# The fourth tile of x in halves ahead of two weight halves, and another division of top-k rounds around a halo softmax

## The chip, the cores and the metric

The kernel runs on all 8 cores of one Trainium2 chip. Each core has a TensorE (PE, matmuls), a VectorE (DVE), a ScalarE (ACT), a GpSimd (POOL) and a SyncE (SP) that issues most loads; 16 DMA engines per core move the data. The metric is the device time in microseconds (us) of the slowest core, the median of several executions. All cores run the same program, each on its own 128 of the 1024 tokens, with the keys computed for all of them.

## What is computed

One decoder layer on x (1 x 1024 x 1024, float32): an RMS norm, one combined projection, an indexed sparse attention with the 256 best keys of each query, a short gated convolution, gates, and a convolutional feed-forward network, then a final norm. Cut to what matters here:

```
xn   = RMSNorm(h)                      # needs the sum of squares of x over its 1024 channels
P    = xn @ W_in                       # q | k | v | idx_q | idx_k | idx_w | conv | gates
dots = idx_q . idx_k ; score = sum_h relu(dots) * idx_w ; causal
top  = top_k(score, 256)               # per query
A    = softmax(q . k[top]) @ v[top]
...
h    = h + (g_a * A + g_c * Cv) @ W_o
h    = h + W_down(silu(gate) * val), [gate|val] = dwconv3(RMSNorm(h) @ W_up)
```

A width-3 causal convolution in the feed-forward part needs the two tokens ahead of a core's own 128. These two halo tokens go through the attention as well, with a separate small softmax (16 rows: 2 tokens x 8 heads).

## The kernel before

**The start.** x arrives as 8 tiles of 128 channels x 1024 tokens, x0 to x7. The weights of the first two products, `ik` (index keys and one value head) and `("k", 0)` (the first pair of key heads), are chunks `C_IK` and `C_KEY[0]`, each of 8 blocks of 128 x 128 (one per tile of x), loaded in halves of 4 blocks. SP issues the loads in one queue, `load_half`, `load_x` and `load_chunk`. A tile of x with a number below `HALVED_X` is loaded, and then worked on, in halves of 512 tokens (the very first half of x0 in two quarters).

Matmuls in float32 accuracy are made of three products of high and low parts. So each tile of x goes through two steps: ScalarE writes `xg_hi = gain * x` in a rounded type (L970), and VectorE writes `xg_lo = gain * x - xg_hi` (L1468). The weight halves go the same way: ScalarE's `hi_half` (L951), VectorE's `lo_half` (L1443). TensorE then does, for each tile k, six matmuls for `ik` and six for `("k", 0)` (L554, L555, L556 in `three`), 12 x 512 columns per tile, waiting with `gained_lo` for each half or tile.

For the norm, ScalarE squares each tile (`square`, L965) in between, and VectorE adds the squares up in place (`add_square`, L1462), seven additions, each counted in `square_sum`. After the eight tiles TensorE does the first index-query chunk (L564), then `token_squares` (L616), which waits for all seven additions and sums over partitions. Ahead of the last additions VectorE writes `xo`, the core's own tokens with gain (L1478), which the index-query chunks need. Further on come the other index-query chunks, the index dots, and the scores on VectorE.

**The top-k and the halo.** VectorE finds the 256 best scores in 32 rounds of two instructions, `MAX8` (L1548) and `MATCH_REPLACE8` (L1549), each waiting for the one before. `topk_rounds(first, last)` runs some of them; the other steps of VectorE are put between by hand. After round 13 come the ranks of the halo's keys (`mcol`), then more rounds, then the steps of the halo's softmax:

1. VectorE adds the mask to the halo's logits `hl`, which TensorE makes (L778), takes their maximum (L1600, L1593);
2. ScalarE's exponential (L1128), which stands in its order behind the copy `co_f` of the first convolution output (L1120) and needs a table load;
3. VectorE's reciprocal of the sums (L1604);
4. ScalarE's scaling by it (L1124), which stands behind a weight cast (L944);
5. TensorE's transposes (L786), in front of the value products for all tokens (L554 to L556, 128 x 448);
6. ScalarE's high part (L1131) and VectorE's low part `hpt_lo` (L1607) of the result.

Each engine runs its instructions in the order written; semaphores make one wait for another.

Of the kernel before, what the change touches and what calls it, by code (L numbers as in the profile page):

```python
# [25 lines left out]
DT = D // P  # L26
# [54 lines left out]

DOWN_PARTS = {"dn_a": slice(0, HALF), "dn_b": slice(HALF, HALF + 256), "dn_c": slice(HALF + 256, D)}
LAST_DOWN = 4
HALVED_X = 3
EARLY_TILES = DOWN_PARTS["dn_c"].start // P
EARLY_DOWN = 6

# [108 lines left out]
def build(nc, xT, gain_dram, iw_dram, wts, consts, cbias_dram, hbias_dram, gfin_dram, out_dram, hs_dram, rr_dram):  # L196
# [134 lines left out]
    with ctx:  # L331
# [104 lines left out]
        def input_loads(d):  # L436

            return HALVES if d < HALVED_X else [slice(0, S)]

# [34 lines left out]
        def _(sp):  # L474
# [7 lines left out]
            def load_half(c, n):  # L482
                s, b = SLOT[c], HALF_BLOCKS[n]
                sp.dma_start(w_raw[s][:, b].rearrange("p a b -> p (a b)"),
                             wts[c][:, b.start * P:b.stop * P]).then_inc(early_loaded[c, n], 16)

            def load_x(d):
                for n, cols in enumerate(input_loads(d)):
                    sp.dma_start(x_in[:, d, cols], xT[d][:, cols]).then_inc(x_loaded[d, n], 16)  # L489
# [3 lines left out]
            load_half(C_KEY[0], 0)  # L493
            load_x(1)
            load_x(2)
            load_half(C_IK, 1)
            load_half(C_KEY[0], 1)
            for d in range(3, DT):
                load_x(d)
            sp.dma_start(iw_raw[:].rearrange("p a b -> p (a b)"), iw_dram).then_inc(iw_in, 16)  # L500
            for p in range(HT):
# [433 lines left out]
        def _(act):  # L935
# [31 lines left out]
            for d in range(DT):  # L967
                for cols in input_steps(d):
                    wait_x(act, d, cols)
                    A.activation(xg_hi[:, d, cols], x_in[:, d, cols], ACT.Copy,  # L970
                                 scale=gain[:, d:d + 1]).then_inc(gained_hi, 1)
                if d == 0:
                    hi_half(C_KEY[0], 0)
                if d == 2:
                    hi_half(C_IK, 1)
                    hi_half(C_KEY[0], 1)
                if d >= 3:
                    square(d - 3)
            act.wait_ge(iw_in, 16)
            A.copy(iw_st[:, :, 0:ROW], iw_raw[:]).then_inc(iw_hi_done, 1)  # L980
            for d in range(DT - 3, DT):
                square(d)

            wait_output(act, "ik")
# [434 lines left out]
        def _(dve):  # L1419
# [44 lines left out]
            for d in range(DT):  # L1464
                for cols in input_steps(d):
                    gained += 1
                    dve.wait_ge(gained_hi, gained)
                    V.scalar_tensor_tensor(xg_lo[:, d, cols], x_in[:, d, cols], gain[:, d:d + 1],  # L1468
                                           xg_hi[:, d, cols].bitcast(f32),
                                           ALU.mult, ALU.subtract).then_inc(gained_lo, 1)  # L1470
                if d == 0:
                    lo_half(C_KEY[0], 0)
                if d == 2:
                    lo_half(C_IK, 1)
                    lo_half(C_KEY[0], 1)
                if d >= 4:
                    add_square(d - 3)
            V.tensor_tensor(xo[:], x_in[:, :, OWN:S], gain[:].unsqueeze(2).to_broadcast([P, DT, NT]),  # L1478
                            ALU.mult).then_inc(xo_done, 1)
            for d in range(DT - 3, DT):  # L1480
                add_square(d)

            dve.wait_ge(ik_hi_done, 1)
# [101 lines left out]
            for a, rows in enumerate((slice(0, HD), slice(HD, P))):  # L1585
                V.tensor_copy(diagonal[rows, a::2, LOW_ROW:LOW_ROW + HQ:NH],
                              q_lo[rows, :, 0:2]).then_inc(q_blocks_done, 1)
            topk_rounds(13, 17)

            def masked_max(name, dst, src, mask, m):  # L1590

# [7 lines left out]

            step(hmask_done, V.tensor_tensor(hmask[0:HQ], hmask[0:HQ], psum("hl")[LOW_ROW:LOW_ROW + HQ], ALU.add))  # L1600
            masked_max("hl", hp[0:HQ], psum("hl")[0:HQ], hmask[0:HQ], negmax[0:HQ, NH:NH + 1])
            topk_rounds(17, 19)
            dve.wait_ge(hexp_done, 1)
            step(hrecip_done, V.reciprocal(recips[0:HQ, NH:NH + 1], sums[0:HQ, NH:NH + 1]))  # L1604
            topk_rounds(19, 20)
            dve.wait_ge(hpt_hi_done, 1)
            V.tensor_tensor(hpt_lo[:].rearrange("p t q h -> p (t q h)"), psum("hpt")[:, 0:P],  # L1607
                            hpt_hi[:].rearrange("p t q h -> p (t q h)").bitcast(f32),
# [232 lines left out]
```

## Time and profile before

| | us |
|---|---|
| median of 3 runs (lowest, highest) | 360.26 (359.85, 360.34) |
| the profiled execution | 359.8 |
| its span on the slowest core (core 4) | 357.9 |
| spans of the eight cores | 356.6 to 357.9 |
| TensorE busy | 347.0, 97% |
| VectorE busy | 281.0, 79% |
| ScalarE busy | 157.6, 44% |
| GpSimd busy | 106.1, 30% |

The span runs from the first to the last instruction of a core; the device time has 1.9 us more around it. TensorE's granted clock is in its upper level in all of the 40 slices of the span (core 4: 0.999 of full speed in the mean). The profile's page is of core 4; the other cores' rows are named as theirs. "xg" is x times gain, "pair" any of the four pairs of accumulator banks, "hp" the halo's probabilities.

### The profile page before, as it was taken

What the parts mean: (1) busy time and instruction counts of PE and PEld (TensorE: products, weight loads), DVE (VectorE), ACT (ScalarE), POOL (GpSimd) and SP (SyncE); (2) the same over time, 40 slices, a digit from 0 to 9 for tenths busy, and PEclk for the clock granted to TensorE, in tenths of its full rate; (3) what the DMA queues carried; (4) which work ended last, traced back from release to release, by engine and by line L of the source; (5) the groups of instructions that cost most, each with busy time, mean ns of one, the idle gap of its engine ahead of it and who ended that gap; (6) DMA issues with size and microseconds to landing.
All of it is one profiled execution on the core that took longest, in us unless ns stands there. A gap on an engine that the chain in (4) does not pass through costs nothing.

```text
span 357.9 us, 6309 instructions; the slowest of 8 cores (356.6 to 357.9 us)
## 1 busy us (share of the span) xinstructions
PE 347.0 (97%) x2498; PEld 321.6 (90%) x2498; DVE 281.0 (79%) x519; ACT 157.6 (44%) x242; POOL 106.1 (30%) x89
## 2 busy tenths in 40 slices
PE   8899999999999999999999999999999999999993
PEld 7688867789999998999988999999999999999983
DVE  2699689999999998999848884315777887886964
ACT  4796564532573227200488871133101122316932
POOL 0000102699799907700480000023002222220000
PEclk9999999999999999999999999999999999999999
DMA  7995430376999944033369425899999999679921
GB/s 157 349 328 180 144 118 3 117 224 196 293 298 335 324 191 171 2 117 117 119 197 297 136 80 161 241 341 327 309 312 326 347 333 329 212 211 274 318 80 60
DMA packets 23845, 77.61 MB, mean 217 GB/s; under 512 B 2812, under 2 KB 4612, under 8 KB 23688
## 3 DMA queue, kind: packets, MB, share of 16 engines
q1 hardware_dynamic: 22340, 73.78, 65.1%
q10 hardware_dynamic: 1476, 3.43, 3.3%
q8 instruction: 20, 0.33, 0.5%
q14 instruction: 9, 0.07, 0.1%
HBM read 74.29 MB, written 0.54 MB: 209 GB/s over the span
## 4 chain that ended last, share of the span: by engine, by line
PE 59%; DVE 28%; ACT 4%; DMA 3%; issue 2%; POOL 2%; SPq 1%; DVEq 0%; ACTq 0%; POOLq 0%
PE pair L564 32%; PE pair L554 7%; PE pair L555 7%; PE pair L556 7%; DVE score L1549 7%; DVE top L1548 7%; DMA x_in<-xT_dram 3%; DVE score L1535 3%; DVE rank_out L1564 2%; DVE tie_out L1568 2%; DVE rank_out L1566 2%; PE pair L831 2%; POOL v_st L1394 2%; PE pair L818 1%; SPq L489 1%
## 5 line engine op out<-in xcount | busy, mean ns | idle before, releaser
L564 PE MATMUL pair<-hg,w_raw 128*128 128x130 f32 x704 | 79.1, 274 | 0.0
L564 PEld LDWEIGHTS pair<-hg,w_raw 128*128 128x128 f32 x704 | 78.9, 190 | 0.0
L564 PE MATMUL pair<-xo,w_raw 128*128 128x130 f32 (+1 forms) x576 | 67.2, 276 | 0.5 <-ACT v_st L1149 0.5
L564 PEld LDWEIGHTS pair<-xo,w_raw 128*128 128x128 f32 x576 | 65.8, 191 | 1.3 <-ACT v_st L1149 1.0
L433 POOL TENSOR_TENSOR w_lo<-w_raw,w_hi 128x1024 fp32r<-128x1024 f32 x10 | 23.6, 2366 | 66.3 <-ACT w_hi L944 66.3
L1548 DVE MAX8 top<-score 128x8 f32<-128x1024 f32 x32 | 39.3, 1227 | 1.0
L1549 DVE MATCH_REPLACE8 score<-top,score 128x1024 f32<-128x1024 f32 x32 | 38.7, 1209 | 0.0
L554 PE MATMUL pair<-xg,w_hi 128*128 128x512 f32 (+1 forms) x81 | 32.4, 400 | 2.1 <-DVE w_lo L1443 1.2
L555 PE MATMUL pair<-xg,w_hi 128*128 128x512 f32 (+1 forms) x81 | 31.4, 387 | 0.0
L556 PE MATMUL pair<-xg,w_lo 128*128 128x512 f32 (+1 forms) x81 | 31.4, 387 | 0.0
L944 ACT CAST w_hi<-w_raw 128x1024 fp32r<-128x1024 f32 x29 | 29.5, 1047 | 2.8 <-DMA w_raw<-wts_dram 2.8
L1224 ACT ACTIVATE sg<-y 128x256 f32<-128x256 f32 x11 | 4.6, 417 | 57.6 <-DVE y L1715 57.6
L1708 DVE TENSOR_SCALAR y<-upm,const 128x128 f32<-128x128 f32 x44 | 23.5, 576 | 0.8
L433 DVE TENSOR_TENSOR w_lo<-w_raw,w_hi 128x1024 fp32r<-128x1024 f32 x19 | 22.1, 1218 | 2.5 <-ACT w_hi L944 2.4
L554 PE MATMUL pair<-w_hi,xg 128*128 128x448 f32 x64 | 23.5, 367 | 0.0
L555 PE MATMUL pair<-w_lo,xg 128*128 128x448 f32 x64 | 23.4, 365 | 0.0
L556 PE MATMUL pair<-w_hi,xg 128*128 128x448 f32 x64 | 23.4, 365 | 0.0
L554 PEld LDWEIGHTS pair<-xg,w_hi 128*128 128x128 f32 x81 | 15.2, 188 | 8.2 <-DVE xg L1468 1.9
L554 PE MATMUL pair<-w_hi,u_hi 128*128 128x256 f32 (+1 forms) x66 | 21.2, 321 | 0.1
L555 PE MATMUL pair<-w_lo,u_hi 128*128 128x256 f32 (+1 forms) x66 | 21.1, 320 | 0.0
L556 PE MATMUL pair<-w_hi,u_lo 128*128 128x256 f32 (+1 forms) x66 | 21.0, 317 | 0.0
L1148 ACT ACTIVATE v_f<-pair,rr 128x448 f32<-128x448 f32 x8 | 5.1, 635 | 30.0 <-PE pair L556 27.7
(252 smaller groups left out, 644.2 us busy)
## 6 DMA issues: line engine op xcount, KB each, us to landing
w_raw<-wts_dram SPq DMA_DIRECT2D x125, 512.0 KB, 8.0
x_in<-xT_dram SPq DMA_DIRECT2D x5, 512.0 KB, 10.7
k_st<-k_lo ACTq DMA_DIRECT2D x8, 256.0 KB, 5.8
x_in<-xT_dram SPq DMA_DIRECT2D x6, 256.0 KB, 7.9
w_raw<-wts_dram SPq DMA_DIRECT2D x4, 256.0 KB, 7.4
s_bc<-hs_dram ACTq DMA_DIRECT2D x1, 1024.0 KB, 4.2
x_res<-xT_dram SPq DMA_DIRECT2D x8, 65.0 KB, 3.3
cbias<-cbias_dram SPq DMA_DIRECT2D x1, 512.0 KB, 17.1
```

The source lines that it names most:

```text
L433: who.tensor_tensor(w_lo[s][:], w_raw[s][:], w_hi[s][:].bitcast(f32), ALU.subtract).then_inc(w_lo_done[lo_engine(c)], 1)
L554: T.matmul(out, a_hi, b_hi, start=first, stop=False)
L555: T.matmul(out, a_hi, b_lo, start=False, stop=False)
L556: return T.matmul(out, a_lo, b_hi, start=False, stop=last)
L564: last = T.matmul(out, w_raw[s][:, first_block + k], x[:, k, cols], start=k == 0, stop=k == blocks - 1)
L831: last = T.matmul(psum(name)[:, a * HALF:a * HALF + 2 * NQ], v_st[:, t, 2 * p + a].rearrange("p x d -> p (x d)"), pt[:, p % 2, t, a].rearr ...
L944: A.copy(w_hi[SLOT[n]][:], w_raw[SLOT[n]][:]).then_inc(w_hi_done, 1)
L1394: G.tensor_tensor(v_st[:, t, 0:VH, 1], by_head(v_f[t % 2][:]), v_st[:, t, 0:VH, 0].bitcast(f32), ALU.subtract).then_inc(v_lo_done, 1)
L1535: V.scalar_tensor_tensor(score[:], rel[:, hh % 2], iw_tok[:, hh:hh + 1], cbias[:] if hh == 0 else score[:], ALU.mult, ALU.add))
L1548: step(topk_step, V.max(top8[:], score[:]))
L1549: step(topk_step, V.match_replace(score[:], top8[:], score[:], TAKEN))
L1708: V.tensor_scalar(dst[:, m], src[:, m, 2:NQ], tap(m, 2), None, ALU.mult).then_inc(tap2_done, 1)
```

## The change

`HALVED_X` goes from 3 to 4: the fourth tile, x3, is loaded and worked on in halves. Its load is issued ahead of the second halves of the two early weight chunks, and ScalarE and VectorE treat it ahead of them too. The squares and their additions begin one tile later. And the rounds around the halo's softmax are divided otherwise: 13 to 16, 16 to 18, 18 to 20 in place of 13 to 17, 17 to 19, 19 to 20. The work in all is the same.

```diff
-HALVED_X = 3
+HALVED_X = 4
...
             load_x(2)
+            load_x(3)
             load_half(C_IK, 1)
             load_half(C_KEY[0], 1)
-            for d in range(3, DT):
+            for d in range(4, DT):
                 load_x(d)
...
-                if d == 2:
+                if d == 3:
                     hi_half(C_IK, 1)
                     hi_half(C_KEY[0], 1)
-                if d >= 3:
-                    square(d - 3)
+                if d >= 4:
+                    square(d - 4)
...
-            for d in range(DT - 3, DT):
+            for d in range(DT - 4, DT):
                 square(d)
...
-                if d >= 4:
-                    add_square(d - 3)
+                if d >= 5:
+                    add_square(d - 4)
...
-            topk_rounds(13, 17)
+            topk_rounds(13, 16)
...
-            topk_rounds(17, 19)
+            topk_rounds(16, 18)
             dve.wait_ge(hexp_done, 1)
             step(hrecip_done, V.reciprocal(recips[0:HQ, NH:NH + 1], sums[0:HQ, NH:NH + 1]))
-            topk_rounds(19, 20)
+            topk_rounds(18, 20)
```

VectorE at the start, from the low parts of the second weight halves to the last additions of squares, before:

```order
L1443 TENSOR_TENSOR w_lo_76<-w_raw_61,w_hi_88 128x512
L1468 SCALAR_TENSOR_TENSOR xg<-x_in,gain,xg 128x1024 x2
L1462 TENSOR_TENSOR sq<-sq 128x1024
L1468 SCALAR_TENSOR_TENSOR xg<-x_in,gain,xg 128x1024
L1462 TENSOR_TENSOR sq<-sq 128x1024
L1468 SCALAR_TENSOR_TENSOR xg<-x_in,gain,xg 128x1024
L1462 TENSOR_TENSOR sq<-sq 128x1024
L1468 SCALAR_TENSOR_TENSOR xg<-x_in,gain,xg 128x1024
L1462 TENSOR_TENSOR sq<-sq 128x1024
L1478 TENSOR_TENSOR xo<-x_in,gain 128x1056
L1462 TENSOR_TENSOR sq<-sq 128x1024 x3
```

and now (all line numbers behind the new line are one higher):

```order
L1469 SCALAR_TENSOR_TENSOR xg<-x_in,gain,xg 128x512 x6
L1444 TENSOR_TENSOR w_lo_75<-w_raw_59,w_hi_87 128x512
L1444 TENSOR_TENSOR w_lo_76<-w_raw_61,w_hi_88 128x512
L1469 SCALAR_TENSOR_TENSOR xg<-x_in,gain,xg 128x1024 x2
L1463 TENSOR_TENSOR sq<-sq 128x1024
L1469 SCALAR_TENSOR_TENSOR xg<-x_in,gain,xg 128x1024
L1463 TENSOR_TENSOR sq<-sq 128x1024
L1469 SCALAR_TENSOR_TENSOR xg<-x_in,gain,xg 128x1024
L1463 TENSOR_TENSOR sq<-sq 128x1024
L1479 TENSOR_TENSOR xo<-x_in,gain 128x1056
L1463 TENSOR_TENSOR sq<-sq 128x1024 x4
```

The first two whole tiles are now x4 and x5 instead of x3 and x4; the halves of x3 went ahead of the weight halves (six in a row, where there were four), and one addition more stands behind `xo`.

VectorE from the last step of the ranks (`qb`) to the halo's mask, before:

```order
L1586 COPY qb<-q_lo 64x4x2 x2
L1548 MAX top_156<-score 128x8
L1549 MATCH_REPLACE score<-top_156,score 128x1024
L1548 MAX top_156<-score 128x8
L1549 MATCH_REPLACE score<-top_156,score 128x1024
L1548 MAX top_156<-score 128x8
L1549 MATCH_REPLACE score<-top_156,score 128x1024
L1548 MAX top_156<-score 128x8
L1549 MATCH_REPLACE score<-top_156,score 128x1024
L1600 TENSOR_TENSOR hmask<-hmask,pair 16x1024
L1593 ISA hp,negmax<-pair,hmask 16x1024
L1593 ISA negmax 16x1
```

and now:

```order
L1587 COPY qb<-q_lo 64x4x2 x2
L1549 MAX top_156<-score 128x8
L1550 MATCH_REPLACE score<-top_156,score 128x1024
L1549 MAX top_156<-score 128x8
L1550 MATCH_REPLACE score<-top_156,score 128x1024
L1549 MAX top_156<-score 128x8
L1550 MATCH_REPLACE score<-top_156,score 128x1024
L1601 TENSOR_TENSOR hmask<-hmask,pair 16x1024
L1594 ISA hp,negmax<-pair,hmask 16x1024
L1594 ISA negmax 16x1
```

The mask and the maximum stand one round further ahead. Two rounds follow up to the reciprocal, as before; behind the reciprocal there are two rounds up to `hpt_lo`, where there was one.

## Rows read from the trace of the kernel before

**Rows 1.** The page, busy time of each engine, share of the span, instructions
```profile
PE 347.0 (97%) x2498; PEld 321.6 (90%) x2498; DVE 281.0 (79%) x519; ACT 157.6 (44%) x242; POOL 106.1 (30%) x89
```

**Rows 2.** Timeline, TensorE, core 4: start us, duration us, line, operation [idle before]
```profile
17.35 0.39 PE L556 MATMUL pair<-xg,w_lo 128*128 128x512 f32 x1
18.20 0.50 PE L554 MATMUL pair<-xg,w_hi 128*128 128x512 f32 x1 [0.46 <-DVE xg L1468]
...
33.73 1.85 PE L616 MATMUL pair<-ones,sq 128*128 128x1 f32 x16
```

**Rows 3.** Timeline, ScalarE, core 4, halves of x1 and x2, then x3, x4
```profile
10.43 2.75 ACT L970 ACTIVATE xg<-x_in,gain 128x512 fp32r<-128x512 f32 x4 [1.09 <-DMA x_in<-xT_dram]
...
15.67 1.15 ACT L970 ACTIVATE xg<-x_in,gain 128x1024 fp32r<-128x1024 f32 x1 [1.23 <-DMA x_in<-xT_dram]
...
17.67 1.13 ACT L970 ACTIVATE xg<-x_in,gain 128x1024 fp32r<-128x1024 f32 x1
```

**Rows 4.** Timeline, TensorE, core 4, around the halo's transposes
```profile
125.35 3.97 PE L778 MATMUL pair<-k_st,qb 128*128 128x512 f32 x16
...
132.73 7.33 PE L564 MATMUL pair<-cv,w_raw 128*128 128x130 f32 x64
140.84 0.64 PE L786 MATMUL pair<-const,hp 16*128 16x16 f32 x8 [0.78 <-ACT hp L1124]
```

**Rows 5.** Timeline, VectorE, core 4, low part of x4 and last three additions
```profile
18.84 1.28 DVE L1468 SCALAR_TENSOR_TENSOR xg<-x_in,gain,xg 128x1024 fp32r<-128x1024 f32 x1 [0.70 <-ACT xg L970]
...
29.84 3.74 DVE L1462 TENSOR_TENSOR sq<-sq 128x1024 f32<-128x1024 f32 x3
```

**Rows 6.** Tile x_in, core 4: issues of x3 and x4, their landing times
```profile
L489 SPq DMA_DIRECT2D x_in<-xT_dram x2: 598/654/711, 6.4 to 7.0; - x2
...
DMA to landing us min/median/max: 9.3/9.7/10.1
```

**Rows 7.** Tile w_raw, core 4: issue of the last weight half, its landing time
```profile
L484 SPq DMA_DIRECT2D w_raw<-wts_dram x1: 711/711/711, 5.6 to 5.6; - x1
...
DMA to landing us min/median/max: 8.2/8.2/8.2
```

**Rows 8.** Tile x_in, core 0: issues of x3 and x4, their landing times
```profile
L489 SPq DMA_DIRECT2D x_in<-xT_dram x2: 432/554/676, 6.1 to 6.8; - x2
...
DMA to landing us min/median/max: 9.8/10.4/10.9
```

**Rows 9.** Timeline, VectorE, core 4, the halo's mask, reciprocal and low part
```profile
131.81 1.21 DVE L1600 TENSOR_TENSOR hmask<-hmask,pair 16x1024 f32<-16x1024 f32 x1
...
139.36 0.15 DVE L1604 RECIPROCAL recips<-sums 16x1 f32<-16x1 f32 x1
...
143.43 0.29 DVE L1607 TENSOR_TENSOR hpt_lo<-pair,hpt_hi 128x128 fp32r<-128x128 f32 x1 [1.33 <-ACT hpt_hi L1131]
```

**Rows 10.** Timeline, VectorE, core 7, the halo's mask and reciprocal
```profile
130.15 1.21 DVE L1600 TENSOR_TENSOR hmask<-hmask,pair 16x1024 f32<-16x1024 f32 x1 [0.33 <-PE pair L778]
...
138.44 0.15 DVE L1604 RECIPROCAL recips<-sums 16x1 f32<-16x1 f32 x1 [0.78 <-ACT hp L1128]
```

**Rows 11.** Timeline, ScalarE, core 4, convolution copy, exponential's end, cast, scaling
```profile
134.72 0.38 ACT L1120 COPY co_f<-pair 128x260 f32<-128x260 f32 x1 [0.23 <-PE pair L564]
...
137.47 0.18 ACT L1128 ACTIVATION_READ_ACCUMULATOR hp<-hp,negmax 16x1 f32 x1
...
137.81 1.04 ACT L944 CAST w_hi<-w_raw 128x1024 fp32r<-128x1024 f32 x1
139.54 1.15 ACT L1124 ACTIVATE hp<-hp,recips 16x1024 f32<-16x1024 f32 x1 [0.69 <-DVE recips L1604]
```

**Rows 12.** Timeline, TensorE, core 0, the halo's transposes
```profile
140.85 0.64 PE L786 MATMUL pair<-const,hp 16*128 16x16 f32 x8 [0.52 <-ACT hp L1124]
```

**Rows 13.** Timeline, VectorE, core 4, the first head's maximum behind the top-k
```profile
181.66 1.23 DVE L1593 CUSTOM_DVE_ANT_0 probs<-pair,score 128x1024 f32<-128x1024 f32 x1 [4.24 <-PE pair L809]
```

**Rows 14.** The cores' spans and granted clock, core 0
```profile
core 0: 357.8 us, clock 0.996
```

More of the change, by code:

```diff
@@ L1472, in _ @@
                     lo_half(C_KEY[0], 0)
-                if d == 2:
+                if d == 3:
                     lo_half(C_IK, 1)
                     lo_half(C_KEY[0], 1)
-                if d >= 4:
-                    add_square(d - 3)
+                if d >= 5:
+                    add_square(d - 4)
             V.tensor_tensor(xo[:], x_in[:, :, OWN:S], gain[:].unsqueeze(2).to_broadcast([P, DT, NT]),
                             ALU.mult).then_inc(xo_done, 1)
-            for d in range(DT - 3, DT):
+            for d in range(DT - 4, DT):
                 add_square(d)
```

## The prediction

> **What bounds the kernel now.** I read the page's busy shares first, then the waits of TensorE, then the order of time of TensorE, ScalarE and VectorE around the two places that the change touches, and the landing times of the loads of x. TensorE is busy for 347.0 of 357.9 us [rows 1]. So the kernel is TensorE's row of matmuls and the few holes in it, and an edit is worth what it takes out of a hole, provided that no other hole opens behind it.
>
> The change aims at two holes. The first is at 18.20 us: the matmuls on the fourth tile of x start 0.85 us after the one before, where the pace is 0.23 us, so 0.62 us are lost [rows 2]. They wait for the low part of that tile, which VectorE makes after ScalarE's high part, which waits 1.23 us for a load [rows 3]. The second is at 140.84 us: TensorE waits 0.78 us for the halo's probabilities, which ScalarE scales [rows 4].
>
> I also looked for what comes due next behind the first hole. At 33.73 us TensorE sums the squares of x over channels and needs all seven additions of VectorE; VectorE starts its last three at 29.84 and ends them at 29.84 + 3.74 = 33.58 [rows 2, 5]. TensorE comes there 0.15 us after VectorE is done. This slack is far smaller than the 0.62 us that the first hole holds.
>
> **Part 1, the fourth tile (x3, counting from x0).** The queue takes x3 in two halves ahead of the two second weight halves, so 512 KB of data leave its way. x3 and x4 were issued at 6.4 and 7.0 us and took 9.3 and 10.1 us, thus landed at 15.7 and 17.1 [rows 6]. The last weight half landed at 5.6 + 8.2 = 13.8 us [rows 7], and the first half of x1 at about 10.4, when ScalarE began on it [rows 3]: five more halves in 3.4 us, 0.69 us each. So x3's halves land at about 13.1 and 13.8, and the two weight halves at about 14.5 and 15.2. ScalarE and VectorE have both halves of x3 ready by about 15.5 and the weight halves before 17, and TensorE wants x3 at 17.35 + 0.23 = 17.58. The first hole closes: -0.62 us at that place.
>
> Nothing is moved ahead of x4, and nothing is taken from ahead of it: 14 halves' worth of bytes lie in front of or in it as before. So I let it land at 17.1 as before. What changes is ScalarE's turn. Before, x4 was done in the shadow of x3: ScalarE began x3 at 15.67, did one square, and began x4 at 17.67, its pace of 2.00 us for a pair [rows 3]. VectorE's part on a tile starts 1.17 us after ScalarE's (17.67 to 18.84), and from 18.84 it runs 12 operations without a gap (four low parts, seven additions, xo) to 33.58, which is 14.74 us, or 1.23 each [rows 3, 5]. Now the additions begin one tile later, so between the low parts of x4 and x5 VectorE has nothing to do: the bubble of 0.70 us in front of x4 [rows 5] comes again in front of x5. The chain is: x4 lands 17.1, ScalarE begins x5 2.00 later, VectorE's low part of x5 starts 1.17 after that, at 20.27, and 11 operations remain: 11 x 1.23 = 13.5, so the last addition ends at 33.8. Before it was 33.58. In a formula that holds for each core: the end moves by the distance from x3's to x4's landing, less 1.24 us. On core 4 that is 1.4 - 1.24 = +0.2; on core 0, where x3 landed at 6.1 + 9.8 = 15.9 and x4 at 6.8 + 10.9 = 17.7, it is 1.8 - 1.24 = +0.6 [rows 6, 8]. TensorE, early by 0.62 us, is at the token sums at 33.1 and stands there until about 33.85. **The start is worth nothing: about +0.1 us on core 4 (its 0.15 of slack takes some), +0.5 on core 0.**
>
> Bounds for the unknown, x4's landing: it can't be much later than before, since its bytes are no more; and at the pace of halves, 0.69 us, instead of the 1.85 us that the whole x3 took behind the last half (13.8 to 15.7), it would come 0.45 us earlier. I take 0.1 to 0.2 earlier, near to the whole loads' row, as x4 itself stays whole. This makes the start worth -0.3 to +0.1 us on core 4 and +0.1 to +0.5 on core 0.
>
> The pace of whole loads here is 524 KB in 1.4 us, 374 GB/s [rows 6]. The Trainium skill, page "DMA: Bandwidth & Descriptors", section "Specifications", puts a core's share of HBM at about 358 GB/s; by that rule only bytes count, x4 lands as late as before, and the start comes out at the upper ends, +0.1 and +0.5. By the pace of halves it would come out at the lower ends.
>
> Further effects, all under cover: TensorE's weight halves are needed at 20.3 us and made by 17; xo is ready at about 29 and needed at 31.3; the weight chunks whose places come free with the first two products are fetched 0.6 us earlier, to the good. SP issues one DMA more, 0.4 to 0.7 us of a queue whose loads wait 8 to 10 us for their data anyway. From 33.85 to 140 TensorE shows no hole, so the shift of the start is carried along by it, and by VectorE's score loop, which begins on TensorE's products.
>
> **Part 2, the rounds.** One round fewer ahead of the halo's mask. On core 4 VectorE starts the mask at 131.81, its rounds being the cause, while the logits were done at 125.35 + 3.97 = 129.32 [rows 4, 9]. One round earlier is 129.2, just before the logits; so the mask now waits for TensorE and starts at about 129.45. A core that was in this position before is core 7: there the mask waits 0.33 us for the logits [rows 10]. From the mask to the reciprocal 7.55 us pass, of which two rounds now as before (139.36 - 131.81) [rows 9]: VectorE is ready at 137.0. But the exponential doesn't move: it stands on ScalarE behind the copy at 134.72 and a table load, and ends at 137.47 + 0.18 = 137.65 [rows 11]. So the reciprocal goes from 139.36 to about 137.75. Core 7 again shows this state: its reciprocal waits 0.78 us for the exponential [rows 10].
>
> ScalarE has a weight cast from 137.81 to 138.85 in front of the scaling [rows 11], so the scaling goes from 139.54 to 138.85, not further, and ends at 140.0. TensorE followed 0.15 us after its end (139.54 + 1.15 = 140.69, start 140.84), now 140.15; its own work ends at 132.73 + 7.33 = 140.06 [rows 4, 11]. **Worth -0.7 us on core 4.** On core 0 the hole is 0.52 [rows 12]: -0.5. On core 7 there was no hole to fill: its reciprocal was already early.
>
> The last subtraction of the halo waits 1.33 us for ScalarE and starts at 143.43 [rows 9]; ScalarE's copy there hangs on GpSimd's products, which don't move. With two rounds instead of one between, VectorE is at it at 137.9 + 5.15 = 143.05, still early, and the number of rounds in all is the same. So the top-k ends when it did, and behind it VectorE waits 4.24 us for TensorE [rows 13]: 0.7 us less of that is no harm. Behind 141 us TensorE's few holes hang on chains that start from its own products, so the gain reaches the end.
>
> **Sum.** Core 4: 357.9 + 0.1 - 0.7 = 357.3. Core 0: 357.8 [rows 14] + 0.5 - 0.5 = 357.8. The metric is the slowest core. With x4 0.1 to 0.2 us earlier than before, core 0 gives 357.6 and core 4 less; which core has the wide distance between x3 and x4 changes from execution to execution. I take 357.5, thus 0.4 us less than before. The profiled execution took 359.8 (1.9 us around its span), so it would be 359.4; the median of the three runs is 360.26, 0.46 above the profiled one, and with the same 0.4 us off it gives **359.9 us**.
>
> **Rivals.**
> (a) *The start counts.* x4 lands at the pace of halves, and the additions end early enough to pass on -0.3 us or more; in the limit TensorE's whole 0.62 us comes through. For it: x3's neighbours landed at 0.69 us each. Against: seven additions and 1.2 us each stand between, and only x4 at 16.3 would let all of it pass. Time: -0.3 - 0.7 = -1.0, in the limit -1.3, so 359.3 to 358.9. Chance 0.2.
> (b) *The halo's part doesn't do what it says.* The mask waits for the logits longer than 0.14 us, or something else on ScalarE stands before the scaling, and TensorE starts the transposes as late as before: the time is that of the start alone, +0.1 to +0.5 on the slowest, 360.4. Against it: core 7's rows. Chance 0.12.
> (c) *Slower.* TensorE's wait at the token sums grows by more than the halo gives back. The price is the distance from x3 to x4 less 1.24 us; on a core with a hole of 0.78 it decides from a distance of 2.0 us, for 0.2% from 2.7, and on a core without a halo hole from 2.0 for the same. Core 0 has 1.8 [rows 8]. 2.7 us would give 361.0. Chance 0.06.
> The forecast itself, a gain of 0 to 0.8 us, has 0.62.
>
> **Numbers.** This kernel's time can be told from no change at about 0.2%, or 0.7 us. The forecast lies within it but for its lower edge (0.02). Faster by more: (a) and that edge, 0.22. Slower by more: (c) and the worst of (b), 0.08. Within: 0.70. The range leaves out the limit of (a) and the far end of (c): 359.1 to 360.6.
>
> **What would show it.** Right: no wait of TensorE on the fourth tile; a new wait of TensorE on VectorE's additions, at about 33.1 us, of some 0.7 us; VectorE's bubble of 0.7 us in front of x5; the reciprocal 1.6 us earlier and waiting for the exponential; the scaling straight behind the weight cast; the wait of 0.78 us at the transposes below 0.15. Wrong: the token sums starting before 33.4 us on core 4's like (then (a)), x4 landing more than 0.4 us from where it did, or the scaling still behind the reciprocal (then (b)).

## The result, and the profile after

The changed kernel is slower. Its median is 363.26 us (362.14 to 364.35, six runs), that of the kernel before, run beside it, 360.3 us; the ratio is 1.0081 with a 95% interval of 1.0054 to 1.0109. The forecast was 359.9 us. The profiled execution took 363.64 us, of which the span of the slowest core (core 2) is 361.3. In some executions of either kernel the cores of a die run at a lower granted clock for most of the span and take some 20 us or more longer; such executions are left out of every ratio and median of spans, and such cores of every count.

The cores of the kernel after, with the mean granted clock of TensorE; before they stood between 356.6 and 357.9 us:

```profile
core 0: 358.2 us, clock 0.997
core 1: 359.1 us, clock 0.993
core 2: 361.3 us, clock 0.995
core 3: 357.9 us, clock 0.998
core 4: 359.7 us, clock 0.993
core 5: 359.6 us, clock 0.991
core 6: 357.3 us, clock 0.997
core 7: 361.0 us, clock 0.989
```

Three cores (0, 3, 6) are about where the forecast had them (357.3 to 357.8), the other five are 1.3 to 3.5 us above it. The program is the same on all of them, so the first question is what these five have that the three don't.

The page of the kernel after, the row of busy time, which answers to [rows 1]. TensorE has the same 2498 matmuls and is busy 2.8 us longer (core 2 here, core 4 before), so its work itself has become longer, apart from any waiting:

```profile
PE 349.8 (97%) x2498; PEld 323.7 (90%) x2498; DVE 281.3 (78%) x520; ACT 157.7 (44%) x243; POOL 106.0 (29%) x89
```

TensorE's timeline on core 2 of the kernel after, around the token sums (start us, duration us, line, operation, idle before), which answers to the last of [rows 2]:

```profile
32.03 1.95 PE L565 MATMUL pair<-xo,w_raw 128*128 128x130 f32 x16
35.20 2.15 PE L617 MATMUL pair<-ones,sq 128*128 128x1 f32 x16 [1.22 <-DVE sq L1463]
37.21 3.48 PE L565 MATMUL pair<-xo,w_raw 128*128 128x130 f32 x16
```

and on core 0:

```profile
32.06 1.95 PE L565 MATMUL pair<-xo,w_raw 128*128 128x130 f32 x16
35.23 1.95 PE L617 MATMUL pair<-ones,sq 128*128 128x1 f32 x16 [1.22 <-DVE sq L1463]
37.04 2.03 PE L565 MATMUL pair<-xo,w_raw 128*128 128x130 f32 x16
```

Up to the token sums the two cores are alike to 0.03 us, with the same new wait of 1.22 us for the last addition of squares. Behind it the same 16 matmuls take 3.48 us on core 2 and 2.03 on core 0. The windows of core 2 say why (us of window, busy time of PE, PEld, DVE, ACT, POOL with their instructions, granted clock, DMA share, GB/s):

```profile
36.00:37.00 1.00, 1.00 (x11) 1.00 (x10) 0.97 (x2) 0.40 (x1) 0.00 (x0) 0.90 0.41 119
37.00:38.00 1.00, 1.00 (x5) 1.00 (x6) 0.81 (x2) 0.33 (x1) 0.00 (x0) 0.50 0.02 8
...
39.00:40.00 1.00, 1.00 (x7) 1.00 (x6) 0.85 (x5) 0.00 (x0) 0.00 (x0) 0.50 0.00 0
40.00:41.00 1.00, 1.00 (x9) 0.99 (x9) 0.03 (x1) 0.27 (x1) 0.00 (x0) 0.90 0.00 0
```

Core 0 of the kernel after, the same stretch:

```profile
36.00:40.00 4.00, 4.00 (x37) 3.99 (x36) 2.62 (x8) 3.00 (x5) 0.00 (x0) 1.00 0.01 3
```

Core 7 of the kernel after:

```profile
36.00:40.00 4.00, 4.00 (x20) 4.00 (x20) 2.02 (x7) 1.73 (x3) 0.00 (x0) 0.50 0.01 4
40.00:44.00 4.00, 4.00 (x26) 3.87 (x26) 1.48 (x4) 1.32 (x2) 0.00 (x0) 0.67 0.37 131
```

Core 4 of the kernel before:

```profile
36.00:40.00 4.00, 4.00 (x38) 3.99 (x37) 2.48 (x11) 2.62 (x5) 0.00 (x0) 1.00 0.43 158
```

The granted clock falls to its lower level, 1.2 GHz, for a stretch behind the wait. TensorE is busy all through it, but does half as much: 20 matmuls in four microseconds on core 7, 37 on core 0. Cores 1, 2, 4 and 5 lose about 1.6 us so, core 7 twice that, and cores 0, 3, 6 nothing. The Trainium skill, page "TensorE: Matmul & The Clock Gate", section "What's actually happening", says that the throttled clock is the default and activity releases it. The rows here agree: the clock is at 1.00 ahead of the wait, and the stretch at 0.50 comes only behind it.

A ledger by stages places all of it. The numbers are means over the eight cores, between the start of the token sums, of the first index dots, and of the halo's transposes:

| stage, us | before | after | change |
|---|---|---|---|
| start of the span to token sums | 33.80 | 34.67 | +0.87 |
| token sums to index dots | 9.33 | 10.63 | +1.30 |
| index dots to halo's transposes | 97.55 | 97.19 | -0.36 |
| transposes to the end | 216.85 | 216.77 | -0.08 |
| span | 357.52 | 359.26 | +1.74 |

Core by core, the second stage is 9.41 to 9.43 us on cores 0, 3 and 6, 11.02 to 11.06 on cores 1, 2, 4 and 5, and 12.63 on core 7. So it comes in steps of 1.6 us.

VectorE on core 2 of the kernel after, which answers to [rows 5]: the low parts of x4 and x5, and the last four additions:

```profile
19.62 1.28 DVE L1469 SCALAR_TENSOR_TENSOR xg<-x_in,gain,xg 128x1024 fp32r<-128x1024 f32 x1 [1.68 <-ACT xg L971]
21.60 1.28 DVE L1469 SCALAR_TENSOR_TENSOR xg<-x_in,gain,xg 128x1024 fp32r<-128x1024 f32 x1 [0.70 <-ACT xg L971]
...
30.15 5.00 DVE L1463 TENSOR_TENSOR sq<-sq 128x1024 f32<-128x1024 f32 x4
```

The bubble of 0.70 us in front of x5 is there, as forecast, and the additions end at 35.15. ScalarE on the same core shows where this began: x4, waited for 1.22 us, at 18.43, which is 17.67 + 0.76 by [rows 3]:

```profile
18.43 1.15 ACT L971 ACTIVATE xg<-x_in,gain 128x1024 fp32r<-128x1024 f32 x1 [1.22 <-DMA x_in<-xT_dram]
```

The halo's part on core 0 of the kernel after, which answers to [rows 4, 9, 11]. VectorE's timeline, mask and reciprocal:

```profile
131.05 1.21 DVE L1601 TENSOR_TENSOR hmask<-hmask,pair 16x1024 f32<-16x1024 f32 x1 [2.96 <-PE pair L779]
...
139.35 0.15 DVE L1605 RECIPROCAL recips<-sums 16x1 f32<-16x1 f32 x1 [0.78 <-ACT hp L1129]
```

ScalarE's cast and scaling:

```profile
139.41 1.04 ACT L945 CAST w_hi<-w_raw 128x1024 fp32r<-128x1024 f32 x1
140.35 1.15 ACT L1125 ACTIVATE hp<-hp,recips 16x1024 f32<-16x1024 f32 x1
```

TensorE, the convolution's products and the transposes:

```profile
134.32 7.33 PE L565 MATMUL pair<-cv,w_raw 128*128 128x130 f32 x64
141.64 0.63 PE L787 MATMUL pair<-const,hp 16*128 16x16 f32 x8
```

The mask waits for TensorE, the reciprocal for the exponential, the scaling stands straight behind the cast, and TensorE has no wait at the transposes on any core.

### The profile page after: what moved, and what is told of

It reads as the page before. It is cut to its first block, busy times and chain, and to the rows that moved or that the text cites. A ratio compares the mean times of both kernels' runs of the same rounds, so it can differ in the third digit from the quotient of the medians.

```text
span 361.3 us, 6312 instructions; the slowest of 8 cores (357.3 to 361.3 us)
## 1 busy us (share of the span) xinstructions
PE 349.8 (97%) x2498; PEld 323.7 (90%) x2498; DVE 281.3 (78%) x520; ACT 157.7 (44%) x243; POOL 106.0 (29%) x89
## 4 chain that ended last, share of the span: by engine, by line
PE 79%; DMA 7%; DVE 6%; ACT 3%; issue 2%; SPq 2%; POOL 2%; DVEq 0%; ACTq 0%; POOLq 0%
PE pair L565 42%; PE pair L555 9%; PE pair L556 9%; PE pair L557 9%; DMA w_raw<-wts_dram 4%; DMA x_in<-xT_dram 3%; DVE sq L1463 2%; PE pair L683 2%; PE pair L832 2%; POOL v_st L1395 2%; SPq L489 1%; DVE xg L1469 1%; PE pair L779 1%; PE pair L819 1%; ACT v_f L1149 1%
## 5 line engine op out<-in xcount | busy, mean ns | idle before, releaser
L565 PE MATMUL pair<-xo,w_raw 128*128 128x130 f32 (+1 forms) x576 | 68.8, 280 | 0.8 <-DMA w_raw<-wts_dram 0.7
L565 PEld LDWEIGHTS pair<-xo,w_raw 128*128 128x128 f32 x576 | 67.5, 194 | 1.6 <-DMA w_raw<-wts_dram 0.9
L557 PEld LDWEIGHTS pair<-xg,w_lo 128*128 128x128 f32 x81 | 15.2, 188 | 3.2
## 6 DMA issues: line engine op xcount, KB each, us to landing
x_in<-xT_dram SPq DMA_DIRECT2D x4, 512.0 KB, 12.6
```

The lines of the kernel that those rows point to most:

```text
L557: return T.matmul(out, a_lo, b_hi, start=False, stop=last)
L565: last = T.matmul(out, w_raw[s][:, first_block + k], x[:, k, cols], start=k == 0, stop=k == blocks - 1)
```

## The experiments

Theory T: the loss is TensorE's idle time ahead of the token sums and, above all, the fall of its granted clock behind it. Rival R1: the rounds do it. Rival R2: the other order of the loads does it by itself. Rival R3: the clock falls by chance, whatever the kernel. The comparisons ran on other chips than the first measurement; the median of the kernel before was 361.57, 361.28 and 361.71 us on the first three of them. A second measure is used beside the ratio: the median of all cores' spans over a kernel's runs, which doesn't hang on the worst core.

**The rounds alone.** The start as in the kernel before.

```diff
-HALVED_X = 4
+HALVED_X = 3
```

> The kernel before with the new division of rounds alone (13-16, 16-18, 18-20); x3 is loaded whole as before. Theory A (the loss of the changed kernel comes from TensorE's wait at the token sums, behind which its granted clock falls to half for 3 to 6 us on some cores; the halo's part is a gain): 0.4 to 0.7 us faster than before, about 359.7; no wait at the transposes, the reciprocal waiting for the exponential, granted clock 0.996 or more on every core. Theory C (the rounds cost something later, in the attention): slower than before by 0.5 us or more, with the clock unchanged.

Measured: ratio 1.000 (0.996 to 1.004), median of the cores' spans 357.7 against 358.3, so -0.6 us. No core has a fall at 34 to 43 us. So the rounds bring the cores' spans down by about what the forecast's -0.7 and -0.5 said, but in the time of the slowest core the expected gain of 0.4 to 0.7 us doesn't show, though the interval has room for it. As the cause of the loss, R1 is out. The slowest core of the profiled execution (core 0, 362.1) lost its time at two places. TensorE waited 1.81 us for x3, with its clock at 0.50 from 22 to 24 us behind it, ahead of all that the rounds touch; and it waited 1.37 us for a weight load at 127.78 us, just ahead of the halo's steps. Such waits for a weight load, of 0.2 to 1.6 us at 122 to 128 us, stand on six of the 86 cores profiled with the new rounds and on none of the 24 with the old, too few to say whether the rounds have a part in them.

**The fourth tile alone.** The rounds as in the kernel before.

```diff
-            topk_rounds(13, 16)
+            topk_rounds(13, 17)
...
-            topk_rounds(16, 18)
+            topk_rounds(17, 19)
...
-            topk_rounds(18, 20)
+            topk_rounds(19, 20)
```

> The x3 part alone: x3 in halves ahead of the second weight halves, squares and additions one tile later, rounds divided as before. Theory A: TensorE waits 1.1 to 1.2 us at the token sums, its clock is granted at half for some us on about half the cores, and the slowest core is one of those: 3 to 4 us slower than before, 363 to 364.5. Theory B (the hole itself and later loads make the loss, the clock is incidental): slower by no more than 1.5 us on cores with the clock down as on those without. Theory C: about as before, 360.3.

Measured: ratio 1.0041 (1.0012 to 1.0071), median of the cores' spans 359.9 against 358.3, +1.6 us. In the profiled execution the clock fell behind the token sums on all eight cores, each after a wait of 1.0 to 1.2 us.

The loss belongs to this part. The run says more: the two parts don't add. TensorE starts the halo's transposes 97.0 us behind the index dots on all eight cores here, with the old rounds, where before it was 97.8 on five cores. So the rounds have nothing left to gain once the fourth tile is changed. The last section has the rows that show how.

**Fillers in the wait.** Ten matmuls on the warm-up tile, with results that nothing reads, ahead of the wait at the token sums.

```diff
+                for n in range(FILLERS):
+                    T.matmul(psum("ssq")[:, HALF:HALF + 2 * NQ], warm[:, 0:P], warm[:], start=True, stop=True)
                 pe.wait_ge(square_sum, SUMS)
```

> The changed kernel with ten matmuls of 128x260 on a constant tile, whose results nobody reads, right before TensorE's wait for the additions of squares: they fill about 1.3 us of its 1.2 us wait and move nothing else. Theory A: the wait in the records is gone or below 0.3 us, the clock is at 0.996 or more on all cores, and the time is that of the cores of the changed kernel whose clock didn't fall: 359.6 to 360.4. Theory B: 362 or more as the changed kernel, since loads and additions are as late as there.

Measured: ratio 1.003 (0.9993 to 1.0068), median of the cores' spans 358.4 against 358.3, where the fourth tile alone had 359.9. TensorE's timeline on core 2 with the fillers:

```profile
34.69 1.43 PE L617 MATMUL pair<-warm 128*128 128x260 f32 x10
36.14 1.95 PE L620 MATMUL pair<-ones,sq 128*128 128x1 f32 x16
```

The window behind them on the same core:

```profile
36.00:40.00 4.00, 3.98 (x36) 3.86 (x35) 2.73 (x5) 3.14 (x4) 0.66 (x2) 1.00 0.18 59
```

TensorE comes to the token sums no earlier than before, the squares are as late as in the changed kernel, but the clock stays at 1.00 on all eight cores in this stretch. That speaks for T against a fall by chance, and against the loads' order as the direct cause of the fall. It isn't a repair that is worth much by the time: the fillers last as long as the wait, and the ratio itself is not told apart from 1. The time that T expected (359.6 to 360.4 us) was missed, at 362.9. Over the repeated runs 45% of the cores' mean granted clocks are below 0.9955; it is 36% in the kernel before on the same chip and 88% with the fourth tile alone. So most of the surplus is gone, and what is left of it stays open.

**Squares at their old places.** The changed kernel with the squares and additions where they were.

```diff
-                if d >= 4:
-                    square(d - 4)
+                if d >= 3:
+                    square(d - 3)
...
-            for d in range(DT - 4, DT):
+            for d in range(DT - 3, DT):
                 square(d)
...
-                if d >= 5:
-                    add_square(d - 4)
+                if d >= 4:
+                    add_square(d - 3)
...
-            for d in range(DT - 4, DT):
+            for d in range(DT - 3, DT):
                 add_square(d)
```

> The changed kernel with the squares and their additions at their old places (first square behind x3, first addition behind x4): the bubble of VectorE ahead of x5 is filled. Theory A: the last addition ends 0.75 us earlier, TensorE waits 0.3 to 0.5 us at the token sums, the clock holds, 359.3 to 360.0. If the wait of 0.4 us is enough for the clock to fall: 362 or more. Theory B: 0.75 us less than the changed kernel, 362.5.

Measured: ratio 0.9987 (0.9961 to 1.0014), median of the cores' spans 358.05 against 358.3. The wait is 0.2 to 0.45 us. Even so the clock fell on cores 0, 2 and 3; cores 2 and 5 have the same wait and differ. TensorE's timeline on core 2:

```profile
34.08 1.95 PE L617 MATMUL pair<-ones,sq 128*128 128x1 f32 x16 [0.41 <-DVE sq L1463]
35.89 2.52 PE L565 MATMUL pair<-xo,w_raw 128*128 128x130 f32 x16
```

and on core 5:

```profile
35.02 1.95 PE L617 MATMUL pair<-ones,sq 128*128 128x1 f32 x16 [0.41 <-DVE sq L1463]
36.83 2.03 PE L565 MATMUL pair<-xo,w_raw 128*128 128x130 f32 x16
```

So R2, the loads by themselves, is out as well: they stand in the new order here, and most of the loss is gone. And a short wait can be enough.

**The changed kernel again, on another chip.**

> The changed kernel as it is, on the chip of the next three, whose kernel before is the same. Theory A (the clock falls behind the wait at the token sums): wait of 1.1 to 1.2 us there on all cores, half clock from about 36 to 40 us on more than half of them, the median of all cores' spans 0.7 to 1.2 us above that of before. Theory B (loads and additions alone): the same spans on cores with and without the fall.

Measured: ratio 1.0052 (1.0033 to 1.0071), median of the cores' spans 359.3 against 357.8, +1.5. The clock fell on cores 0, 1, 4, 6 and 7, on two of them for the double length. The result is not one of a single chip.

**Squares at their old places and four fillers.**

> The changed kernel with the squares and additions at their old places and four matmuls of 128x260 on a constant tile ahead of the token sums, for the 0.2 to 0.5 us of wait that are left. Theory A: no fall of the clock between 34 and 42 us on any core, the median of the cores' spans 0.5 to 1.0 us below before, and better than with the squares alone, where 3 of 8 cores still fell. Theory B: the same as with the squares alone.

Measured: ratio 0.9983 (0.9964 to 1.0002), median of the cores' spans 356.9 against 357.8, -0.9. No wait at the token sums and no fall behind them on any core. The closed hole (0.62) and the halo's part (0.6) together would be -1.2; this version has most of it.

**The token sums one index-query chunk later.** The squares stay late. The order list in `schedule` is changed to match.

```diff
-            four_pairs("iq", C_IQ, [token_squares, index_weights, small_transposes])
+            def squares_and_weights():
+                token_squares()
+                index_weights()
+            four_pairs("iq", C_IQ, [lambda: None, squares_and_weights, small_transposes])
```

> The changed kernel with the token sums one index-query chunk (1.8 us of matmuls) later in TensorE's order; squares and additions stay late. Theory A: TensorE has work where it waited, the wait of 1.2 us is gone, no fall of the clock there, and the 0.6 us of the closed first hole come through: median of the cores' spans 1.0 to 1.4 us below before (halo's 0.6 included), unless the reciprocal roots, now 1.5 us later, make TensorE wait at the small transposes. Theory B: the late additions still set the time through the norm's chain, no better than 0.6 us below before.

Measured: ratio 0.9986 (0.996 to 1.0011), median of the cores' spans 356.95 against 357.8, -0.85. TensorE on its core 4: real work fills the place, and a wait of 0.59 us appears at the small transposes, which need the token sums' outcome:

```profile
31.20 3.73 PE L565 MATMUL pair<-xo,w_raw 128*128 128x130 f32 x32
34.77 1.84 PE L617 MATMUL pair<-ones,sq 128*128 128x1 f32 x16
...
40.16 0.23 PE L640 MATMUL pair<-const,iw_T 8*128 8x8 f32 x1 [0.59 <-DVE iw_T L1506]
```

No core's clock fell at 34 to 42 us. Waits of 0.5 to 0.6 us at this other place did not bring a fall up to 48 us on any of the seven cores that had them.

**The fourth tile early, but whole.** `load_x(3)` stays ahead of the two second weight halves, in one piece of 1024 tokens.

```diff
-HALVED_X = 4
+HALVED_X = 3
```

> The changed kernel but x3 loaded and worked on whole, at its new place ahead of the second weight halves. Tells why x4 landed 0.6 us later than before. If the two-part load costs the queue: x4 at about 17.2 us in the mean of the cores and the wait at the token sums 0.6 to 0.8 us. If it is the start as a whole or the chip: x4 at 17.9 and the wait 1.1 to 1.2 as in the changed kernel. TensorE would find x3 ready at about 16.5, ahead of 17.6, in either case.

Measured: ratio 1.0057 (1.0037 to 1.0076), median of the cores' spans 359.05 against 357.8. x4 landed at 17.3 to 19.1 us, mean 17.7, like in the changed kernel (17.2 to 18.4, mean 17.9), and the clock fell on six cores. The halving is neither the cause of the loss nor of x4's landing.

**Late squares in the kernel before.** Nothing else is changed: the loads, the halves and the rounds are those of before. This takes the suspected cause by itself.

```diff
-                if d >= 3:
-                    square(d - 3)
+                if d >= 4:
+                    square(d - 4)
...
-            for d in range(DT - 3, DT):
+            for d in range(DT - 4, DT):
                 square(d)
...
-                if d >= 4:
-                    add_square(d - 3)
+                if d >= 5:
+                    add_square(d - 4)
...
-            for d in range(DT - 3, DT):
+            for d in range(DT - 4, DT):
                 add_square(d)
```

> The kernel before with one thing changed: each square and each addition one tile later (first square behind x4, first addition behind x5); loads, halves and rounds as before. If the late additions make the wait at the token sums (theory A), the last addition ends about 0.7 to 0.8 us later than before, TensorE waits 0.5 to 0.7 us there though the first hole is open as before, the clock falls on some of the cores (with a wait of 0.4 it fell on 3 of 8), and the median of the cores' spans is 0.6 to 1.8 us above before. If the earlier x3 is needed for the loss: same as before within 0.2 us.

Measured: ratio 1.0034 (1.0001 to 1.0067), median of the cores' spans 358.6 against 357.8, +0.8. The clock fell behind the token sums on cores 1, 3, 5 and 6. Cores 0 and 7 had no wait there and no fall. TensorE's timeline on core 5:

```profile
34.18 1.95 PE L616 MATMUL pair<-ones,sq 128*128 128x1 f32 x16 [0.21 <-DVE sq L1462]
35.99 3.02 PE L564 MATMUL pair<-xo,w_raw 128*128 128x130 f32 x16
```

The window behind it:

```profile
36.00:40.00 4.00, 4.00 (x24) 3.89 (x24) 1.67 (x7) 2.41 (x5) 0.00 (x0) 0.60 0.02 2
```

A wait of 0.21 us was followed by a loss of 1.6 us, in the kernel before with one edit that moves no load and takes no work away or adds any. This is the strongest single support for T, by the cores' rows more than by the time, whose interval only just leaves out 1.

**Versions to beat both.** First the token sums one chunk later together with the squares at their old places:

> The changed kernel with the token sums one index-query chunk later and the squares at their old places. The wait of 0.6 us at the small transposes, which the late token sums alone had, should shrink to 0.2 or nothing, and no wait is left at the token sums: median of the cores' spans 1.1 to 1.5 us below before, the time about 0.3% below. If the norm's chain from the token sums' end sets the transposes, the wait of 0.5 stays: then 0.9 us below.

Measured: too few executions for a ratio; the median of the spans of the cores that can be counted, over all eight executions, is 356.4 against 357.8, and in the profiled execution none of the six cores counted has a wait at the token sums or the small transposes. Then the same with 18 warm-up matmuls in place of 10, for the load of x0 that some executions wait for:

```diff
-        WARM_UP = 10
+        WARM_UP = 18
```

> The last kernel with 18 instead of 10 warm-up matmuls of 128x128 ahead of the first wait for x0: 0.9 us more of work in a wait that is up to 1.9 us long when x0 lands late, behind which the clock falls at 8 to 13 us on one or two of eight cores. Expected: no wait of over 1.0 us on x0, fewer falls at 8 to 13 us, the same median of the cores' spans (-0.2 to +0.2), and a slowest core 0.5 to 1 us earlier: 358.8 to 359.6. If the warm-up delays the first products where x0 lands early: 0.3 us later, no gain.

Measured: ratio 0.9939 (0.9912 to 0.9967), from three executions only, at 359.1 to 360.2 us. The same kernel again, on another chip:

> The version of the run before with everything in it (token sums one chunk later, squares at their old places, 18 warm-up matmuls), again on another draw of the chip, because the first had few undisturbed executions. If the idle time of TensorE ahead of the token sums and its granted clock behind it are the whole loss: ratio 0.994 plus or minus 0.003, no wait at the token sums (before: none of 0.2 us or more), the index dots starting 7.4 to 7.5 us after the token sums (which now stand one chunk later), the mean of the cores' spans 356 to 357, and no core with a granted clock of 0.5 between 34 and 43 us. If the first result was chance: ratio 0.998 to 1.000 and falls of the clock there on one or more cores.

Measured: median 359.5 us, ratio 0.9961 (0.9931 to 0.9992), cores' spans 355.4 to 357.6. In neither profiled execution did a core's clock fall between 34 and 43 us, though cores 2 and 3 of the second waited 0.22 and 0.26 us at the small transposes. TensorE on core 0 of the second, with no wait at any of the three:

```profile
35.98 1.84 PE L617 MATMUL pair<-ones,sq 128*128 128x1 f32 x16
...
40.65 0.22 PE L640 MATMUL pair<-const,iw_T 8*128 8x8 f32 x1
...
43.43 0.50 PE L687 MATMUL pair<-ik_hi,iq_hi 64*128 64x512 f32 x2
```

This version is faster than the kernel before by 0.4 to 0.6%, and so than the changed one. What the 18 warm-up matmuls add to it is not told apart.

**All of them together.** In the kernels that have the token sums at their own place, a core's distance from the token sums to the index dots tells whether its clock fell: 9.3 to 9.45 us, or 11.0 to 11.1, or 12.6. (One core, core 5 of the rounds alone, has 9.81 with the clock at 1.00 throughout: it waited 0.28 us at the small transposes.) Counted over ten profiled executions of eight cores:

| wait of TensorE at the token sums | cores | clock fell behind it |
|---|---|---|
| none | 32 | 0 |
| 0.19 to 0.50 us | 15 | 7 |
| 0.68 to 1.24 us | 33 | 24 |

The kernels are before, after, the rounds alone, the fourth tile alone, the two with fillers, squares at their old places, the changed kernel again, whole tile early, and late squares. The double length (12.6 us) is seen on six cores, all with waits of 0.79 us or more. R3 falls by the first line: 31 of 48 cores with a wait fell, and none of 32 without.

Waits of TensorE at other places from 17 us on, over all fourteen profiled executions (110 cores), hardly ever brought a fall:

| place | waits | their length, us | clock fell behind |
|---|---|---|---|
| tiles of x, 17 to 24 us | 45 | 0.15 to 1.83 | 1 (the wait of 1.81) |
| small transposes | 10 | 0.22 to 0.59 | 0 |
| weight and key loads, 122 to 130 us | 9 | 0.23 to 1.61 | 0 |
| halo's transposes | 12 | 0.52 to 0.79 | 0 |

So it is not a wait as such that is dear, but a wait at the token sums. What stands behind that wait, and behind none of the others, is 16 matmuls of one column each, 1.95 us in all. Whether they make the difference no run tested.

## Why the prediction was wrong

Point by point, by its own steps:

- **The first hole closes.** Right: before, all eight cores stood at x3, for 0.18 to 1.18 us; after, none does. On cores 0, 2 and 7 a part of it came back one tile later, 0.34, 0.33 and 0.15 us at x4, which the forecast didn't have. TensorE's timeline on core 2:

```profile
21.05 0.47 PE L555 MATMUL pair<-xg,w_hi 128*128 128x512 f32 x1 [0.33 <-DVE xg L1469]
```

- **"x4 lands at 17.1 as before", 0.1 to 0.2 earlier taken.** Wrong in size. It landed at 17.2 to 18.4 us over the cores, mean 17.9, against 17.3 before. Whether the new order of loads does this stays open: with the old order, in the rounds alone, x4 landed at 17.7 to 19.0 us, mean 18.4, on another chip, so executions differ by more than that. ScalarE waited 1.22 us for it on core 2.
- **Bubble in front of x5, end of the additions.** The chain was right: from the low part of x4 to the end of the additions is 15.5 us on core 2 (19.62 to 35.15), and the forecast had 2.0 + 13.5. It began later, with x4.
- **TensorE waits 0.7 us at the token sums.** The right place and cause, the wrong size: 1.13 to 1.23 us on all cores. The forecast's arrival at 33.1 and end of additions at 33.8 were 33.5 and 34.65 in the mean.
- **"The start is worth nothing: about +0.1 us on core 4, +0.5 on core 0."** This is the step that failed. Two of its terms were wrong. The delay of the additions, and with it of the token sums, was sized too small, and the wait was priced at its own length, as if TensorE went on behind it at the pace it had before; for the clock the sum had nothing. What the runs showed in its place: a wait there brings a fall of the granted clock on most cores, at 1.6 us a time and 3.2 on some, and the metric takes the worst of eight cores. The ledger has +0.87 for the later token sums and +1.30 for the stage behind them, in the mean of the cores. The rows of the kernel before gave no sign of the second: behind its waits of 0.18 to 1.18 us at x3, on all eight cores, and of 0.52 to 0.79 us at the halo's transposes, on six, no clock fell. What they did show is that the slack at the token sums was 0.15 us, so that any delay of the additions makes a wait at a place where none had stood.
- **"From 33.85 to 140 TensorE shows no hole, so the shift of the start is carried along by it."** True for holes and not enough: a stretch without a hole can still be longer.
- **The halo's -0.7 and -0.5.** Mechanism right at every step that [rows 4, 9 to 12] named; by the rounds alone -0.6 in the median of the cores' spans, while the ratio of 1.000 doesn't tell it from nothing. But the parts were summed, and they overlap: with the fourth tile changed, the same hole is already closed.
- **Rival (c)** was the one that came, a longer wait at the token sums, but priced at the distance of the landings alone, with 2.7 us needed for 0.2%. With the clock's price it decides at a wait of some tenths of a microsecond. Its chance of 0.06 went with that price.

The sum for the slowest core can be closed with the measured terms. Forecast for a core like core 4: 357.3. Core 2: token sums 1.35 later (35.20 against 33.85), the stage behind them 1.73 longer (11.06 against 9.33), and 0.95 between index dots and transposes, of which 0.73 is one wait for a weight load:

```profile
126.92 2.05 PE L565 MATMUL pair<-xo,w_raw 128*128 128x130 f32 x16 [0.73 <-DMA w_raw<-wts_dram]
```

357.3 + 1.35 + 1.73 + 0.95 = 361.3, the measured span. Why that weight load was late on this core no run tested.

## What to carry to other kernels

On a core whose TensorE is busy without a break, a new wait of a few tenths of a microsecond can cost several times its length. It did so here at one place, 1.6 us against waits of 0.2 to 1.2, and hardly ever at the others. So price it at its length first, put one fall into the slower case, and look at the granted clock behind it on all cores. Where a consumer such as these token sums has slack of 0.15 us, move it behind the next independent block of matmuls before anything upstream of it is made later. And don't add two gains that lie at different ends of the same race between two engines until one run has both and one run has each.

## What the runs showed of the hardware

**A short wait can halve the clock, or not.** Cores with equal waits and equal work around them (0.41 us on cores 2 and 5, 1.22 on cores 0 and 2, above) parted: one fell, one did not. What decides between them these runs don't tell; the place counts too, by the second table above. At the start of the kernel the same was seen behind a late x0: of 14 cores in the same fourteen executions that waited 1.0 us or more for it, nine ran at 0.50 for a stretch between 8 and 14 us, and so did three that waited 0.95 to 0.97. Waits for the low part of a weight half, up to 2.36 us at 9 to 13 us, were followed by one in 3 of 64. Core 2 of the late squares waited 2.85 us for x0, and then, with a wait of 1.22 us at the token sums, did not fall there; its distance to the index dots is 9.42 us:

```profile
10.00:13.00 3.00, 2.75 (x11) 2.33 (x11) 2.81 (x5) 3.00 (x7) 0.00 (x0) 0.50 1.03 383
36.00:40.00 4.00, 2.78 (x25) 2.70 (x25) 3.83 (x4) 2.18 (x3) 0.66 (x2) 1.00 0.38 145
```

**Small VectorE instructions end with GpSimd's.** This is how the parts come to overlap. Ahead of the halo's rounds VectorE has a few instructions of 128x16. VectorE's timeline on core 4 of the kernel before:

```profile
117.69 1.05 DVE L1576 TENSOR_SCALAR rank<-rank 128x16 f32<-128x16 f32 x1
...
118.99 1.05 DVE L1580 TENSOR_TENSOR rank<-rank,acausal 128x16 f32<-128x16 f32 x1
```

GpSimd's on the same core:

```profile
117.66 1.05 POOL L1364 TENSOR_TENSOR conv_tmp<-cst,const 128x520 f32<-128x520 f32 x1
118.79 1.22 POOL L1365 TENSOR_TENSOR cst<-cst,conv_tmp 128x520 f32<-128x520 f32 x1
```

L1576 starts 0.03 us behind GpSimd's instruction and ends with it, at 118.7; L1580 starts 0.20 us behind the next one and ends with that, at 120.0. VectorE's on core 0 with the fourth tile alone:

```profile
120.70 0.17 DVE L1577 TENSOR_SCALAR rank<-rank 128x16 f32<-128x16 f32 x1
...
121.12 0.91 DVE L1581 TENSOR_TENSOR rank<-rank,acausal 128x16 f32<-128x16 f32 x1
```

Here the first comes as GpSimd's instruction of 1.05 us, from 119.78, is about to end, and takes 0.17 us. VectorE's first top-k round starts 16.7 us behind the index dots with the fourth tile changed, 16.9 before; these 0.2 us let it slip into the gap and save 0.88 more, so VectorE comes to the mask 1.1 us sooner (87.6 against 88.75 us behind the dots), and the hole at the transposes is gone. Six of the eight cores with the fourth tile alone come to the mask at 87.6 and two at 86.4; of those before, five at 88.75. Where the 0.2 us come from was not found. That the instructions hold each other up is read from these rows; no run changed GpSimd's work. The Trainium skill, page "SBUF — State Buffer", section "Who interferes with whom", says that a VectorE instruction with two inputs in SBUF contends with a GpSimd instruction that reads SBUF; the rows of L1580, with its two inputs, agree.
